# A two-layer retention/attention backbone: norm sums, norm parts and squares in another order, and X blocks loaded ahead of the first key weights

## The chip, the cores and the metric

The kernel runs on all 8 NeuronCores of one Trainium2 chip. Each core computes one of the 8 batch elements on its own, with the same program, and the cores exchange nothing. The time is the device time of the slowest core in microseconds (us). The engines are PE (TensorE), ACT (ScalarE), DVE (VectorE), POOL (GpSimd) and SP (SyncE); DMA transfers are issued from the queues of SP and POOL.

## What is computed

The reference is a backbone of two layers over 2048 latent tokens and a prefix of 256 context tokens, with 1024 channels:

```python
for l in range(2):
    mod_x = silu(c) @ w_ada[l] + b_ada[l]          # six vectors of 1024: shift, scale, gate, twice
    hx = rmsnorm(x, norm_mix[l]) * (1 + sc1) + sh1
    hc = the same for the context h, with c_ctx's vectors
    p = hx @ w_in[l]                               # retention q,k,v,gate | MLA q rank 256, kv rank 128, rope key | pooling
    ox = concat(retention_bidir(p), mla_attention(p), centred_pooling(p)) @ w_out[l]
    x = x + g1 * ox
    x = x + g2 * square(relu(modulate(rmsnorm(x), sh2, sc2) @ w_ff1[l])) @ w_ff2[l]
    # layer 0 alone does the same to the context, which layer 1 still reads as keys and values
return rmsnorm(x, norm_final)
```

Inputs and output are float32; the kernel's products are bfloat16 with float32 sums.

## The kernel before

X stays in on-chip memory, channels on partitions: 8 chunks of 128 channels by 2304 tokens. The tokens are cut into five blocks: block 0 is the context (256 columns), blocks 1 to 4 are 512 columns each. Layer 0 works on all five, layer 1's queries and MLP on blocks 1 to 4.

**Stages of a layer.** The token mix (keys, values, retention states, latent projections, pooling, retention outputs), attention (8 heads by block, exponentials on ACT), and the MLP. The MLP is cut into 8 groups of 512 hidden channels. A job is one group of one block: `f1`, 4 slices of 8 matmuls each (H times W1), whose relu ACT writes to `rl` (two buffers) and whose square, the activation, DVE writes to `h1`; and `f2`, 8 slices of 4 matmuls, each added to X by one update on DVE. `f2` of a job runs after `f1` of the next one. Layer 0 has 40 jobs, layer 1 has 32.

**The norms.** Each block's norm takes four steps. `G`: ACT squares X into `sqn`, two chunks at a time, four instructions (two blocks' squares in attention are DVE's). `E`: 8 matmuls of `sqn` by ones sum them on PE, and two instructions on ACT (Ln, Exp) make the roots in `rsn`. `P`: eight parts, DVE multiplies a chunk of X by scale and root into `tmp` or `tmpn` (two buffers each), and ACT adds the shift and writes H. There is one `sqn`, so a block's squares wait for the sums of the one before. A block's first product needs its last part.

**What sets the order.** The functions `mix_plan`, `attention_plan` and `mlp_plan` write out one list of steps for each stage, and `merge` lays several lists into one another evenly. All five engine programs walk the same list and each takes from it what is its own; so a step's place in the list is its place on every engine's queue, and an engine whose turn it is waits there, whatever stands behind. Step `A` is the product of one 512-column slice of `w_ada` (the modulation), `W` an output projection slice of attention, `T` a transpose of attention's output through PSUM bank 7, copied to `mixA`, and `F` a part of the final norm that goes out by DMA. PSUM banks are given out in turn (`r % 8`, `r % 7`); a product waits until its bank has been read.

**Loads.** The first weights of layer 0 (`first_weights`), the slices of `w_ada` and the MLP's W1 and W2 are issued from POOL's queue in program order; a wait there holds all that is behind it. X, the tables and the rope blocks are issued from SP's queue. Slices of `w_ada` for layer 1 have two buffers (`wadaB`), and are issued two to each of the groups 3 to 7, behind that group's W1 and W2.

The change touches `mix_plan` (line 79), `mlp_plan` (line 221), `transposes` and `projection` of PE (743, 754), ACT's MLP loop, DVE's MLP loop with a new helper `activated`, and the first loads of POOL and SP.

## Time and profile before

| | us |
|---|---|
| median of 3 runs | 2377.03 (2373.45 to 2482.9) |
| the profiled execution | 2379.07 |
| its span on the slowest core (core 5) | 2377.5 |
| spans of the 8 cores | 2364.7 to 2377.5 |

| engine | busy us | share of span | instructions |
|---|---|---|---|
| PE | 2013.1 | 85% | 14778 |
| DVE | 1197.9 | 50% | 2032 |
| ACT | 1111.5 | 47% | 1370 |
| POOL | 187.8 | 8% | 243 |

The span is the time from the first to the last instruction of a core; the execution's own time is 1.6 us longer. A busy share is an average over stages: attention lies from about 386 to 684 us and from 1555 to 1856 us, the MLPs from about 699 to 1293 us and from 1872 to 2360 us. The chain that ended last goes through PE for 69% of the span, ACT 10%, DVE 9%, DMA 5%.

### The profile page before, as it was taken

The page shows a single profiled execution, that of the slowest core. Times are in us where ns is not written, and L with a number is a line of the kernel's source. Part 1 is how long each engine was busy: PE and PEld are TensorE (multiplying, and loading weights), DVE is VectorE, ACT ScalarE, POOL GpSimd, SP SyncE. Part 2 cuts the span into 40 slices and gives each one's busy share as a digit, 9 for nine tenths or more (in the row PEclk, how much of TensorE's full clock was granted, in tenths as well). Part 3 has the DMA queues.
Part 4 walks back from the last instruction along what each step waited for, and adds up shares of the span by engine and source line. Part 5 has one row for each costly group of instructions (what it writes and reads, how often), then busy time and mean ns, then how long its engine had stood idle before and what let it go on. Part 6 is the DMA issues. An engine that isn't in the chain of part 4 may idle for free.

```text
span 2377.5 us, 41130 instructions; the slowest of 8 cores (2364.7 to 2377.5 us)
## 1 busy us (share of the span) xinstructions
PE 2013.1 (85%) x14778; PEld 999.3 (42%) x14778; DVE 1197.9 (50%) x2032; ACT 1111.5 (47%) x1370; POOL 187.8 (8%) x243
## 2 busy tenths in 40 slices
PE   0678778999966999998996887789999779999996
PEld 0234333555533455554552333335555334444442
DVE  1455656222334666664665655642223456666657
ACT  2534346999874211112125433579998531111123
POOL 1012230000000000000000032300000000000000
PEclk9888989999987999998997998999999989999998
DMA  9523103420060443344100041120001412232004
GB/s 187 144 38 66 36 10 65 73 37 2 2 107 5 74 64 59 57 71 72 18 10 1 28 85 37 25 50 2 2 2 19 72 18 36 37 50 39 1 1 142
DMA packets 85953, 109.42 MB, mean 46 GB/s; under 512 B 8128, under 2 KB 62912, under 8 KB 85504
## 3 DMA queue, kind: packets, MB, share of 16 engines
q0 software_dynamic: 67968, 71.05, 19.9%
q1 hardware_dynamic: 17792, 35.75, 4.7%
q8 instruction: 127, 2.08, 0.4%
q14 instruction: 66, 0.54, 0.1%
HBM read 169.18 MB, written 8.39 MB: 75 GB/s over the span
## 4 chain that ended last, share of the span: by engine, by line
PE 69%; ACT 10%; DVE 9%; issue 7%; DMA 5%; POOL 1%; DVEq 0%; ACTq 0%; POOLq 0%; SPq 0%
PE psS L524 51%; PE psO L524 7%; ACT PT L884 6%; PE psT L524 6%; PE psO L804 4%; ACT sqn L884 2%; DVE X L468 2%; DMA wadaA<-w_ada 1%; DVE tmpn L1122 1%; DVE tmp L1122 1%; DMA rope<-ropeP 1%; DMA X<-xT 1%; DMA wadaB<-w_ada 1%; DVE psS L1093 1%; PE psS L699 0%
## 5 line engine op out<-in xcount | busy, mean ns | idle before, releaser
L884 ACT ACTIVATE PT<-psS 128x1536 bf16<-128x1536 f32 (+1 forms) x392 | 532.6, 1480 | 50.8 <-PE psS L524 47.6
L524 PE MATMUL psS<-H,W 128*128 128x512 bf16 (+1 forms) x1968 | 424.9, 372 | 14.4 <-ACT H L884 13.0
L524 PE MATMUL psS<-h,W 128*128 128x512 bf16 (+1 forms) x1976 | 430.8, 369 | 2.6 <-ACT rl L884 1.3
L468 DVE SCALAR_TENSOR_TENSOR X<-psS,modT,X 128x512 f32<-128x512 f32 (+1 forms) x573 | 400.9, 718 | 47.5 <-PE psS L524 21.1
L884 ACT ACTIVATE rl<-psS 128x512 f32<-128x512 f32 (+1 forms) x246 | 140.6, 572 | 589.8 <-PE psS L524 585.1
L1093 DVE TENSOR_TENSOR h<-rl 128x512 bf16<-128x512 f32 (+1 forms) x288 | 190.5, 663 | 371.5 <-ACT rl L884 371.5
L524 PE MATMUL psS<-qTh,kTm 128*128 128x512 bf16 (+1 forms) x1168 | 315.5, 378 | 29.3 <-ACT PT L884 22.7
L524 PEld LDWEIGHTS psS<-H,W 128*128 128x128 bf16 x1968 | 194.3, 99 | 231.0 <-issue 28.9
L524 PEld LDWEIGHTS psS<-h,W 128*128 128x128 bf16 x1976 | 193.7, 98 | 214.1 <-issue 6.5
L804 PEld LDWEIGHTS psO<-vaug,PT 128*128 128x128 bf16 x4640 | 188.7, 97 | 116.2 <-issue 45.4
L804 PE MATMUL psO<-vaug,PT 128*128 128x65 bf16 x4640 | 205.2, 193 | 18.4 <-DVE otok L1093 13.1
L1093 DVE TENSOR_TENSOR qTh<-psT,ropeQ 128x512 bf16<-128x512 f32 (+1 forms) x72 | 47.7, 662 | 267.1 <-PE psT L524 266.9
L524 PEld LDWEIGHTS psS<-qTh,kTm 128*128 128x128 bf16 x1168 | 88.0, 97 | 94.4 <-issue 48.0
L524 PE MATMUL psS<-sqn,ones 128*128 128x512 bf16 (+1 forms) x120 | 43.7, 533 | 90.8 <-ACT sqn L884 90.8
L468 DVE SCALAR_TENSOR_TENSOR X<-psT,modT,X 128x512 f32<-128x512 f32 (+1 forms) x92 | 65.6, 714 | 73.2 <-PE psT L524 71.5
L468 DVE SCALAR_TENSOR_TENSOR X<-psO,modT,X 128x512 f32<-128x512 f32 (+1 forms) x127 | 91.0, 717 | 13.0 <-PE psO L524 8.9
L884 ACT ACTIVATE H<-tmp,modT 128x512 bf16<-128x512 f32 (+1 forms) x72 | 49.9, 698 | 72.2 <-DVE tmp L1122 72.2
L524 PE MATMUL psO<-h,W 128*128 128x512 bf16 (+1 forms) x328 | 80.8, 369 | 0.7 <-DVE X L468 0.7
L884 ACT ACTIVATE H<-tmpn,modT 128x512 bf16<-128x512 f32 (+1 forms) x80 | 53.6, 678 | 59.4 <-DVE tmpn L1122 54.4
L1508 POOL DMA_DIRECT2D W<-w_ff x16 | 14.1, 881 | 844.8 <-DVE qTh L1093 421.7
L884 ACT ACTIVATE sqn<-X 128x1024 bf16<-128x1024 f32 (+1 forms) x76 | 72.0, 1000 | 15.1 <-DMA X<-xT 11.5
L524 PE MATMUL psO<-H,W 128*128 128x512 bf16 (+1 forms) x336 | 75.3, 367 | 0.0
(276 smaller groups left out, 1936.8 us busy)
## 6 DMA issues: line engine op xcount, KB each, us to landing
W<-w_ff POOLq DMA_DIRECT2D x32, 1024.0 KB, 8.8
wadaB<-w_ada POOLq DMA_DIRECT2D x12, 1024.0 KB, 14.3
X<-xT SPq DMA_DIRECT2D x4, 2048.0 KB, 16.4
rope<-ropeR SPq DMA_DIRECT2D x16, 512.0 KB, 3.6
outT<-ost SPq DMA_DIRECT2D x32, 256.0 KB, 2.5
wadaC<-w_ada POOLq DMA_DIRECT2D x6, 1024.0 KB, 8.3
wadaA<-w_ada POOLq DMA_DIRECT2D x4, 1024.0 KB, 25.1
rope<-ropeP SPq DMA_DIRECT2D x8, 512.0 KB, 3.8
```

The costliest lines, as they stand in the source:

```text
L468: return e.scalar_tensor_tensor(out=X[:, oc, t0:t0 + n], in0=src, scalar=mod(l, gvi, oc, 1 if bi == 0 else 0), in1=X[:, oc, t0:t0 + n], op ...
L524: return e.matmul(out, lhsT, rhs, start=start, stop=stop)
L804: o = e.matmul(psO[:, qt * 65:(qt + 1) * 65], PT[c % 3][:, j, qt * 128:(qt + 1) * 128], vaug[:, kt, h, :], start=first and qt == 0 and j = ...
L884: return e.activation(out=out, in_=in_, func=func, **kw)
L1093: return e.tensor_tensor(out=out, in0=a, in1=b, op=op)
L1122: e.scalar_tensor_tensor(out=tmp[c % 2][:, 0:n], in0=X[:, c, t0:t0 + n], scalar=A[:, l, c, w:w + 1], in1=rsn[bi % 2][:, 0:n], op0=ALU.mult ...
L1508: e.dma_start(out=W1[g % 3][:, :, :], in_=w1[:, :, g * 512:(g + 1) * 512]).then_inc(*s.up("W1%d" % (g % 3), (l, g), 16))
```

## The change

There are five edits.

1. Start. SP issues X of block 2 right behind block 1, ahead of the value weights, and block 3 where block 2 stood. POOL issues `Wk` and `Wvu` only when X of block 1 has landed, and `w_ada` slices 4 and 5 when block 3 has. In the plan of layer 0's token mix, block 1's whole norm and block 2's sums stand ahead of the first keys; `E` of blocks 3 and 4 stands ahead of `A` and behind the merged stage; `centre(0)` (value weights) follows block 1's parts.
2. Layer 1's token mix: block 3's sums move into the end of layer 0's MLP; block 4's squares stand beside block 0's keys, block 3's parts beside block 1's.
3. MLP, both layers: in each job a later block's squares (`G`) stand ahead of the parts (`P`) of the next; the first block's parts stand together ahead of the `W` slices. The same at the end, for the next layer's or the final norm.
4. The last block's copies to `mixA` are ACT's, not DVE's. Layer 1's `A` steps start two jobs later.
5. DVE's activation of slice f is done at the step of slice f + 1, that of slice 3 at the third update.

The name of the change also speaks of retention outputs in the old order; no line of the diff touches them.

ACT at layer 0's entry to the MLP, where block 1's last parts (`H<-tmp`, 512 columns), job 0's relus (`rl`, 256 columns) and block 2's squares (`sqn`) stand. Before:

```order
L884 ACTIVATE rl_155<-psS 128x256
L884 ACTIVATE H<-tmp_158,modT 128x512
L884 ACTIVATE H<-tmp_157,modT 128x512
L884 ACTIVATE rl_156<-psS 128x256
L884 ACTIVATE H<-tmp_158,modT 128x512
L884 ACTIVATE sqn<-X 128x1024
L884 ACTIVATE rl_155<-psS 128x256
L884 ACTIVATE sqn<-X 128x1024 x2
L884 ACTIVATE rl_156<-psS 128x256
L884 ACTIVATE sqn<-X 128x1024
L884 ACTIVATE rsn_170<-psS,epsb 128x512
L884 ACTIVATE rsn_170<-rsn_170 128x512
```

And now:

```order
L885 ACTIVATE H<-tmp_158,modT 128x256
L885 ACTIVATE sqn<-X 128x1024 x4
L885 ACTIVATE H<-tmp_157,modT 128x512
L885 ACTIVATE rl_155<-psS 128x256
L885 ACTIVATE H<-tmp_158,modT 128x512
L885 ACTIVATE H<-tmp_157,modT 128x512
L885 ACTIVATE rl_156<-psS 128x256
L885 ACTIVATE H<-tmp_158,modT 128x512
L885 ACTIVATE H<-tmp_157,modT 128x512
L885 ACTIVATE rl_155<-psS 128x256
L885 ACTIVATE H<-tmp_158,modT 128x512
L885 ACTIVATE H<-tmp_157,modT 128x512
```

The four squares stand together ahead of all eight parts of block 1; before, they stood behind them, and the roots of their block followed.

DVE in the next job, `f1` of block 1 with `f2` of block 0; `h` is the activation, `tmp` a norm part, `X` an update. Before:

```order
L1122 SCALAR_TENSOR_TENSOR tmp_157<-X,A_57,rsn_170 128x512
L1093 TENSOR_TENSOR h_154<-rl_156 128x512
L1122 SCALAR_TENSOR_TENSOR tmp_158<-X,A_57,rsn_170 128x512
L1093 TENSOR_TENSOR h_154<-rl_155 128x512
L1122 SCALAR_TENSOR_TENSOR tmp_157<-X,A_57,rsn_170 128x512
L1093 TENSOR_TENSOR h_154<-rl_156 128x512
L1122 SCALAR_TENSOR_TENSOR tmp_158<-X,A_57,rsn_170 128x512
L468 SCALAR_TENSOR_TENSOR X<-psS,modT,X 128x256
L1122 SCALAR_TENSOR_TENSOR tmp_157<-X,A_57,rsn_170 128x512
L468 SCALAR_TENSOR_TENSOR X<-psS,modT,X 128x256
L1122 SCALAR_TENSOR_TENSOR tmp_158<-X,A_57,rsn_170 128x512
L468 SCALAR_TENSOR_TENSOR X<-psS,modT,X 128x256
```

And now:

```order
L1101 TENSOR_TENSOR h_154<-rl_155 128x512
L1101 TENSOR_TENSOR h_154<-rl_156 128x512
L1101 TENSOR_TENSOR h_154<-rl_155 128x512
L468 SCALAR_TENSOR_TENSOR X<-psS,modT,X 128x256
L1130 SCALAR_TENSOR_TENSOR tmp_157<-X,A_57,rsn_170 128x512
L468 SCALAR_TENSOR_TENSOR X<-psS,modT,X 128x256
L1130 SCALAR_TENSOR_TENSOR tmp_158<-X,A_57,rsn_170 128x512
L1101 TENSOR_TENSOR h_154<-rl_156 128x512
L468 SCALAR_TENSOR_TENSOR X<-psS,modT,X 128x256
L1130 SCALAR_TENSOR_TENSOR tmp_157<-X,A_57,rsn_170 128x512
L468 SCALAR_TENSOR_TENSOR X<-psO,modT,X 128x256
L1130 SCALAR_TENSOR_TENSOR tmp_158<-X,A_57,rsn_170 128x512
```

The parts have left the activations of `f1` and stand between the updates of `f2`; the fourth activation stands two updates later than before.

PE in the MLP's seventh to ninth job, where layer 1's first modulation slice (`silc,wadaB`) stands. Before:

```order
L524 MATMUL psS<-H,W_148 128x512 x8
L524 MATMUL psO<-H,W_148 128x512 x8
L524 MATMUL psS<-H,W_148 128x512 x16
L524 MATMUL psS<-h_154,W_149 128x256 x8
L524 MATMUL psS<-silc,wadaB_159 128x2 x32
L524 MATMUL psS<-h_154,W_149 128x256 x4
L524 MATMUL psO<-h_154,W_149 128x256 x4
L524 MATMUL psS<-h_154,W_149 128x256 x16
```

And now:

```order
L524 MATMUL psO<-h_153,W_149 128x512 x4
L524 MATMUL psS<-h_153,W_149 128x512 x4
L524 MATMUL psS<-H,W_148 128x512 x32
L524 MATMUL psS<-h_154,W_149 128x512 x4
L524 MATMUL psO<-h_154,W_149 128x512 x4
L524 MATMUL psS<-silc,wadaB_159 128x2 x32
L524 MATMUL psS<-h_154,W_149 128x512 x20
L524 MATMUL psO<-h_154,W_149 128x512 x4
L524 MATMUL psS<-H,W_148 128x512 x32
```

The slice stood in the job that works on block 1's `f1` and block 0's `f2` (256 columns), and stands now two jobs later.

The diff:

```diff
--- before.py
+++ after.py
@@ -83,7 +83,7 @@
 
     out = []
     if l == 0:
-        out += norm_sums(0, "mix") + norm_parts(0, "mix") + [("G", 1, i, "mix") for i in range(4)]
+        out += norm_sums(0, "mix") + norm_parts(0, "mix") + norm_sums(1, "mix") + norm_parts(1, "mix") + norm_sums(2, "mix")
 
     def states(b):
         t = tiles_of(b)
@@ -98,16 +98,16 @@
             main.append(("L", "lk"))
         main += [("vu", b, tb) for tb in tiles_of(b)]
         if l == 0:
-            nrm = ([("E", b + 1, "mix")] + norm_parts(b + 1, "mix") if b < 4 else []) + ([("G", b + 2, i, "mix") for i in range(4)] if b < 3 else [])
+            nrm = norm_parts(b + 1, "mix") + [("G", b + 2, i, "mix") for i in range(4) if b < 3] if 1 <= b < 4 else []
         elif b == 0:
-            nrm = [("E", 3, "mix")] + norm_parts(3, "mix")
-        elif b == 1:
-            nrm = [("G", 4, i, "mix") for i in range(4)] + [("E", 4, "mix")]
+            nrm = [("G", 4, i, "mix") for i in range(4)]
         else:
-            nrm = norm_parts(4, "mix") if b == 2 else []
+            nrm = norm_parts(b + 2, "mix") if b < 3 else []
         out += merge(main, states(b - 1) if b else [], nrm)
+        if l == 1 and b == 1:
+            out.append(("E", 4, "mix"))
         if l == 0 and b in (1, 2):
-            out.append(("A", 3 + b))
+            out += [("E", b + 2, "mix"), ("A", 3 + b)]
     out += [("L", "cq"), ("L", "outp"), ("L", "ukv")]
 
     def shared(b):
@@ -226,7 +226,7 @@
     jobs = [(g, bi) for g in range(8) for bi in blocks]
 
     last = blocks[-1]
-    steps = merge([("T", last, 0), ("T", last, 1)] + [("W", last, oc) for oc in range(6)], norm_parts(blocks[0], "mlp"))
+    steps = [("T", last, 0), ("T", last, 1)] + norm_parts(blocks[0], "mlp") + [("W", last, oc) for oc in range(6)]
     ada = [] if final else [("A", j) for j in range(12)]
     for it in range(len(jobs) + (0 if final else 1)):
         main = []
@@ -237,11 +237,11 @@
         if it:
             main += [("f2", it - 1, oc) for oc in range(8)]
         other = []
+        if it + 2 < nb:
+            other += [("G", blocks[it + 2], i, "mlp") for i in range(4)]
         if it + 1 < nb:
             other += norm_parts(blocks[it + 1], "mlp")
-        if it + 2 < nb:
-            other += [("G", blocks[it + 2], i, "mlp") for i in range(4)]
-        if it >= nb and it % 2 == 0 and ada:
+        if it >= nb + 2 and it % 2 == 0 and ada:
             other.append(ada.pop(0))
         if not final and it == 6 * nb - 2:
             other.append(("B",))
@@ -249,14 +249,14 @@
             other.append(("C",))
         done = it - 2 - 7 * nb
         nm = "fin" if final else "mix"
+        if done >= 0:
+            other += [("G", blocks[done], i, nm) for i in range(4)]
         if done >= 1:
             other += [("F", blocks[done - 1], c) for c in range(8)] if final else norm_parts(blocks[done - 1], nm)
-        if done >= 0:
-            other += [("G", blocks[done], i, nm) for i in range(4)]
         steps += merge(main, other)
         if it + 2 < nb:
             steps.append(("E", blocks[it + 2], "mlp"))
-        if 0 <= done and (final or done < 3):
+        if 0 <= done:
             steps.append(("E", blocks[done], nm))
     if final:
         b, f2 = blocks[-2], [("f2", len(jobs) - 1, oc) for oc in range(8)]
@@ -741,6 +741,7 @@
             rel[b] = [("act", ("ln", nm, bi))]
 
         def transposes(l, bi, half):
+            copier = "act" if bi == 4 else "dve"
             nq = BLK[bi][1] // 128
             if half == 0:
                 e.wait_ge(*s.at("dve", ("Nb", l, bi)))
@@ -749,7 +750,7 @@
                 for qt in range(nq):
                     o = tr(psT[:, (p * nq + qt) * 128:(p * nq + qt + 1) * 128], otok[(bi + 1) % 2][:, qt, (2 * half + p) * 128:(2 * half + p + 1) * 128])
             o.then_inc(*s.up("pe", ("T", l, bi, half)))
-            rel[7] = [("dve", ("T", l, bi, half))]
+            rel[7] = [(copier, ("T", l, bi, half))]
 
         def projection(l, bi, oc, b):
             n = BLK[bi][1]
@@ -757,7 +758,7 @@
                 e.wait_ge(*s.at("Woutm", l))
             free(b)
             if oc == 0:
-                e.wait_ge(*s.at("dve", ("T", l, bi, 1)))
+                e.wait_ge(*s.at("act" if bi == 4 else "dve", ("T", l, bi, 1)))
             for p in range(4):
                 o = mm(bank(b, 0, 128, 0, n), Wout_m[:, p, oc * 128:(oc + 1) * 128], mixA[:, p, 0:n], p == 0, p == 3)
             o.then_inc(*s.up("pe", ("W", l, bi, oc)))
@@ -1068,6 +1069,13 @@
 
             jobs, steps = MPLAN[l]
             for st in steps:
+                if st[0] == "T":
+                    _, bi, half = st
+                    n = BLK[bi][1]
+                    if half == 0:
+                        e.wait_ge(*s.at("pe", ("W", l, bi - 1, 7)))
+                    e.wait_ge(*s.at("pe", ("T", l, bi, half)))
+                    act(mixA[:, 2 * half:2 * half + 2, 0:n], psT[:, 0:2 * n].rearrange("p (a i) -> p a i", a=2), AF.Copy).then_inc(*s.up("act", ("T", l, bi, half)))
                 if st[0] in ("P", "G", "E"):
                     nm = st[2] if st[0] == "E" else st[3]
                     nm = (nm, 1 if nm == "mix" else l)
@@ -1167,6 +1175,14 @@
             e.wait_ge(*s.at("pe", ("W", l, bi, oc)))
             xup(e, l, 2, oc, bi, bank(b, 0, 128, 0, BLK[bi][1])).then_inc(*s.up("dve", ("W", l, bi, oc)))
 
+        def activated(l, jobs, it, f):
+
+            n = BLK[jobs[it][1]][1]
+            if f == 0 and it >= 2:
+                e.wait_ge(*s.at("pe", ("f2", l, it - 2, 7)))
+            e.wait_ge(*s.at("act", ("rl", l, it, f)))
+            tt(h1[it % 2][:, f, 0:n], rl[f % 2][:, 0:n], rl[f % 2][:, 0:n], ALU.mult).then_inc(*s.up("dve", ("h1", l, it, f)))
+
         def squares(l, bi, i):
 
             t0, n = BLK[bi]
@@ -1189,7 +1205,7 @@
                     continue
                 if op == "P":
                     part(("mix", l), st[1], st[2], tmpn)
-                    if l == 0 and st[1] == 0 and st[2] == 7:
+                    if l == 0 and st[1] == 1 and st[2] == 7:
                         centre(0)
                     continue
                 if op == "scan":
@@ -1345,10 +1361,9 @@
                     squares(l, st[1], st[2])
 
             jobs, steps = MPLAN[l]
+            pending = None
             for st in steps:
-                if st[0] == "T":
-                    channels(l, st[1], st[2])
-                elif st[0] == "W":
+                if st[0] == "W":
                     attended(l, st[1], st[2], st[3])
                 elif st[0] == "P":
                     part((st[3], l if st[3] == "mlp" else 1), st[1], st[2], tmp2 if st[3] == "mlp" else tmpn)
@@ -1362,14 +1377,14 @@
                         ada_a(1, 0)
                         ada_a(1, 1)
                 elif st[0] == "f1":
-                    _, it, f, b = st
-                    n = BLK[jobs[it][1]][1]
-                    if f == 0 and it >= 2:
-                        e.wait_ge(*s.at("pe", ("f2", l, it - 2, 7)))
-                    e.wait_ge(*s.at("act", ("rl", l, it, f)))
-                    tt(h1[it % 2][:, f, 0:n], rl[f % 2][:, 0:n], rl[f % 2][:, 0:n], ALU.mult).then_inc(*s.up("dve", ("h1", l, it, f)))
+                    if pending:
+                        activated(l, jobs, *pending)
+                    pending = st[1:3]
                 elif st[0] == "f2":
                     _, it, oc, b = st
+                    if pending and (pending[0] == it or pending[1] == 3 and oc >= 2):
+                        activated(l, jobs, *pending)
+                        pending = None
                     e.wait_ge(*s.at("pe", ("f2", l, it, oc)))
                     if jobs[it][0] and oc == 0:
                         e.wait_ge(*s.at("dve", ("fx", l, it - len(QB[l]), 7)))
@@ -1489,11 +1504,12 @@
         load("perm", 0, perm[:, :], perm_d)
         for j in range(4):
             ada(0, j)
+        e.wait_ge(*s.at("X1", 0))
         first_weights(0)
         load("bands", 0, bands[:, :], bands_d)
-        for j in (4, 5):
-            e.wait_ge(*s.at("X%d" % (j - 2), 0))
-            ada(0, j)
+        e.wait_ge(*s.at("X3", 0))
+        ada(0, 4)
+        ada(0, 5)
         for l in range(2):
             mix(l)
             if l == 0:
@@ -1580,9 +1596,10 @@
         load_x(0)
         e.wait_ge(*s.at("wada03", (0, 3)))
         load_x(1)
+        load_x(2)
         load_values(0)
         e.wait_ge(*s.at("Wu", 0))
-        load_x(2)
+        load_x(3)
         for l in range(2):
             before = ("dve", ("Wv", l))
             for q in ("k", "p", "q"):
@@ -1591,7 +1608,6 @@
                     e.dma_start(out=rope[:, :, :], in_=(ropeP_d if q == "p" else ropeR_d)[bi - 1].rearrange("p (a t) -> p a t", a=2)).then_inc(
                         *s.up("rope", (l, q, bi), 16))
                     if l == 0 and q == "k" and bi == 1:
-                        load_x(3)
                         load_x(4)
                     before = ("dve", ("p2", l, bi) if q == "p" else (q + "2", l, bi, 1))
             e.wait_ge(*s.at("pe", ("S", l, 4, 1, 1)))
```

## Rows read from the trace of the kernel before

**Rows 1.** Waits, whole span: engine, line, whom it waited for; total us, times, longest.

```profile
PE psS L524 <- ACT sqn L884: 90.8, 10, 18.5
PE psO L524 <- ACT sqn L884: 12.4, 2, 8.5
```

**Rows 2.** Timeline, layer 0's MLP entry: start us, us, instructions [idle before <- releaser].

```profile
698.83 3.65 PE L524 MATMUL psS<-H,W 128*128 128x256 bf16 x32 [0.95 <-DVE tmp L1122]
713.25 3.57 PE L524 MATMUL psS<-sqn,ones 128*128 128x512 bf16 x8 [10.77 <-ACT sqn L884]
716.62 1.97 PE L524 MATMUL psO<-H,W 128*128 128x512 bf16 x8
...
741.45 3.20 PE L524 MATMUL psS<-H,W 128*128 128x512 bf16 x8
...
768.28 3.62 PE L524 MATMUL psS<-H,W 128*128 128x512 bf16 x16
...
787.43 9.24 PE L524 MATMUL psS<-H,W 128*128 128x512 bf16 x32 [5.17 <-ACT H L884]
```

**Rows 3.** Groups of instructions: operation, shapes, count | busy us, mean ns | idle before.

```profile
L468 DVE SCALAR_TENSOR_TENSOR X<-psS,modT,X 128x512 f32<-128x512 f32 (+1 forms) x573 | 400.9, 718 | 47.5 <-PE psS L524 21.1 <-issue 0.2
L1093 DVE TENSOR_TENSOR h<-rl 128x512 bf16<-128x512 f32 (+1 forms) x288 | 190.5, 663 | 371.5 <-ACT rl L884 371.5
L1122 DVE SCALAR_TENSOR_TENSOR tmp<-X,A,rsn 128x512 f32<-128x512 f32 (+1 forms) x72 | 50.8, 714 | 0.0
L1163 DVE COPY mixA<-psT 128x1024 bf16<-128x1024 bf16 (+1 forms) x18 | 11.9, 662 | 15.6 <-PE psT L527 15.6
```

**Rows 4.** Timeline, two places on DVE in that entry.

```profile
748.20 0.69 DVE L1093 TENSOR_TENSOR h<-rl 128x512 bf16<-128x512 f32 x1 [1.40 <-ACT rl L884]
...
760.93 2.06 DVE L468 SCALAR_TENSOR_TENSOR X<-psS,modT,X 128x512 f32<-128x512 f32 x3
```

**Rows 5.** Timeline, layer 1's MLP entry.

```profile
1871.82 7.07 PE L524 MATMUL psS<-H,W 128*128 128x512 bf16 x32 [2.69 <-ACT H L884]
...
1890.74 2.00 PE L524 MATMUL psO<-H,W 128*128 128x512 bf16 x8
...
1916.67 2.68 PE L524 MATMUL psS<-H,W 128*128 128x512 bf16 x8
...
1936.61 8.07 PE L524 MATMUL psS<-H,W 128*128 128x512 bf16 x24 [5.17 <-ACT H L884]
```

**Rows 6.** Timeline, end of layer 0's MLP and start of layer 1's token mix.

```profile
1235.90 5.34 PE L524 MATMUL psS<-H,W 128*128 128x512 bf16 x24
...
1258.73 3.57 PE L524 MATMUL psS<-H,W 128*128 128x512 bf16 x14
...
1285.58 5.09 PE L524 MATMUL psS<-h,W 128*128 128x512 bf16 x20
...
1304.15 1.91 PE L524 MATMUL psS<-H,Wk 128*128 128x256 bf16 x16
```

**Rows 7.** Waits of PE from 790 to 1150 us.

```profile
PE psS L524 <- DMA wadaB<-w_ada: 10.3, 1, 10.3
```

**Rows 8.** Timeline, the kernel's start.

```profile
47.90 0.95 ACT L884 ACTIVATE H<-tmpn,modT 128x256 bf16<-128x256 f32 x2 [0.24 <-DVE tmpn L1122]
...
56.81 3.89 ACT L884 ACTIVATE sqn<-X 128x1024 bf16<-128x1024 f32 x4 [7.96 <-DMA X<-xT]
...
81.81 1.94 PE L524 MATMUL psT<-H,Wk 128*128 128x512 bf16 x8
...
103.19 3.57 PE L524 MATMUL psS<-sqn,ones 128*128 128x512 bf16 x8 [6.91 <-ACT sqn L884]
```

**Rows 9.** Windows: us, busy PE, PEld, DVE, ACT, POOL (count); clock, DMA share, GB/s.

```profile
57.00:60.00 3.00, 0.00 (x0) 0.00 (x0) 0.37 (x1) 3.00 (x4) 0.00 (x0) 1.00 1.05 381
815.00:850.00 35.00, 35.00 (x237) 18.25 (x235) 19.44 (x33) 7.16 (x12) 2.02 (x3) 1.00 0.38 61
```

**Rows 10.** Timeline, ScalarE's last squares but one block.

```profile
2345.13 3.90 ACT L884 ACTIVATE sqn<-X 128x1024 bf16<-128x1024 f32 x4
```

## The prediction

> **What bounds the kernel now.** I read the cores first (the slowest spans 2377.5 us), then TensorE's (PE's) waits over the whole span, then the timeline wherever one of those waits is long. Two facts carry the argument. In the middle of the MLP PE has no idle time: from 815 to 850 us it is busy for all 35.00 us at a granted clock of 1.00, its upper level of 2.4 GHz [rows 9]. Nothing that reorders ScalarE and VectorE can shorten that. Over the whole span, however, PE waits 90.8 + 12.4 = 103.2 us for `sqn`, the squares that a block's norm is summed from [rows 1]. The timeline puts those waits at the stage edges, where a norm must be ready before its block's first product. So the question is how much of the edges goes, and what is late next.
>
> Names: a job is one block's `f1` (4 slices, 32 matmuls) with the preceding job's `f2` (8 slices, 32 matmuls). 32 matmuls of 512 columns take 7.07 us at full pace [rows 5], 6.9 from start to start, so a whole job needs 13.9. VectorE (DVE) starts its updates every 0.66 us (three in 2.06) [rows 4]; an update of X plus a norm part is 1.32.
>
> **Layer 0's entry to the MLP.** Before, the jobs' `f1` start at 698.83, 716.62, 741.45, 768.28 and 787.43 [rows 2]. ScalarE (ACT) squares a block only after the norm parts of the block before it. Those parts go slowly, because DVE stops for each activation: 1.40 us before `h<-rl` in a job's first half [rows 4]. With squares first, the sums find their squares done in every job, and what is late next is the last norm part (H). I follow that chain.
> - Job 0: the two copies of `mixA` go to ACT. DVE takes 0.66 for 1024 columns [rows 3]; ACT took 0.97 per 1024 for squares (3.89 for four) [rows 8], so about +0.3 each. The 0.95 wait for a norm part before `f1` goes [rows 2]. Start 698.5.
> - Job 1: `W` is finished by DVE near 699.8. Eight parts with three activations between them, ACT alternating H and relu, take 8.5. Start 708.4 (was 716.62).
> - Job 2: `f1` 7, first `f2` slice 0.8, then DVE alternates eight half-width updates (0.39) with eight parts (0.66) and one activation: 9.0; H 0.9. Start 726.1 (was 741.45).
> - Job 3: 7 + 1.2 + 8 x 1.32 + 0.66 + 0.9 = 20.3, and 1.7 for PE at its lower clock after a gap of about 4 us: 748.1 (was 768.28).
> - Job 4: roots 1.3, then 8 parts, 8 updates and 4 activations at 0.66 = 13.2, H 0.9, against PE's own 13.9 plus 1.7: 764 (was 787.43).
>
> That is 23 less. Bounds: 15 if each remaining gap costs as much again, 28 if the gaps vanish.
>
> **The clock's share.** After 5.17 us without work PE needed 9.24 us for 32 matmuls [rows 2], after 2.69 us 7.07 [rows 5]: a restart costs 2.2 or nothing. I charge 1.7, nearer the first, for each gap of some 4 us that I leave in. The Trainium skill, TensorE: Matmul & The Clock Gate, section "HAM oscillation — how this bites in real kernels", speaks against the change here: it says a kernel that keeps interrupting PE with short waits pays the slow clock after each of them. By it even the gaps of 2 to 3 us (ahead of job 1 in both entries, and ahead of the last sums and the last job) would be charged, 4 x 2.2 = 8.8 us, and the sum would be 2311; by the 7.07 row it is the 2302 below.
>
> **Layer 1's entry.** Four blocks, so two `sqn` waits. Starts before: 1871.82, 1890.74, 1916.67, 1936.61 [rows 5]. All eight parts ahead of `W` cost ACT and DVE nothing on PE's path and remove the 2.69 wait: 1869.7. Then the same chains: eight parts and three activations, 1881; 20.3, 1901.3; PE's 13.9 plus 1.7 or DVE's 15.4, 1917. That is 19; I take 18, bounds 12 and 22.
>
> **End of layer 0's MLP and layer 1's first keys.** Before: 1235.90, 1258.73, 1285.58 and the first key product at 1304.15 [rows 6]: three sums, each behind squares that follow eight parts. After: job at 1235.9, 13.9 of product and 1.7 of sums, 1251.5; again 15.6, 1267.1; 7 for the last `f2`. Squares of block 3 start when its last update is in, some 3 us after PE's last slice of that job, and end near 1276.6. The parts of block 2 are held behind them on ACT, so the bank of the first key product is free near 1283: 21 earlier. Given back: block 3's eight parts now run beside block 1's keys (0.66 each on DVE, 5.3), covered mostly by PE's own 12 us there, and four squares (3.9) on ACT ahead of the first raw keys. I take 19, bounds 12 and 24. DVE is the cover; were it full, all 5.3 would show.
>
> **The modulation slices.** Layer 1's `ada` starts two jobs later (`it >= nb + 2`). The eleventh now meets its weights: PE waited 10.3 us for `wadaB` [rows 7], because that transfer is issued behind the loads for g=7 and its product stood in the next job. It missed its weights by 10.3 us; two jobs, 2 x 13.9 = 27.8 us, are more. POOL's later slices and W loads are held up to two jobs longer, with five jobs to spare. Gain 10.3 and a restart of 2.2: 12.5, bounds 10 and 13.
>
> **The start.** The first X block's parts end on ACT at 48.85 [rows 8]. Squares of block 1 waited until 56.81 for X. Now X of block 1 is moved ahead of `Wk` and `Wvu`; alone at 381 GB/s, the highest rate [rows 9], 2.1 MB takes 5.5 us, at half of that 11, so it lands at 47 to 53. I take 48: all 16 DMA engines are free for it. Squares to 52.7, sums 3.6, roots 1.3, eight parts 6.8, squares 3.9, sums 3.4: first keys at 72.5 (were ahead of that sum), block 1's keys at 78 (81.81 before [rows 8]), with two roots ahead. In the next stage parts start at once; the squares that PE waited 6.91 for come 7 earlier. `A 4` and `A 5` now stand behind the sums, 0.95 each on the path. Gain 6; bounds -2 (X lands at 53 and `Wvu` behind it delays the values) and 10.
>
> **The tail.** The final norm's parts of block 1 no longer fill DVE's free time in `f1` but alternate with updates: the last X update before the squares at 2345.13 [rows 10] comes 1.3 later. Loss 1.3, bounds 0 and 3. The third part of the change's name, retention outputs, is in no line of the diff: 0.
>
> **Sum.** 23 + 18 + 19 + 12.5 + 6 - 1.3 = 77.2. The profiled execution's own time is 2379.07, 2.0 above the median of 2377.03; 2379.1 - 77.2 = 2301.9, I say 2302. All small ends: 15 + 12 + 12 + 10 - 2 - 3 = 44, 2335. All large: 28 + 22 + 24 + 13 + 10 = 97, 2282.
>
> **Rivals.**
> - DVE becomes the bound of the edges. For: X and part alternate at 1.32 against PE's 0.87 per slice. Against: DVE's 1.40 stops go. If half of the three edges' 60 is given back, 2332. Chance 0.14.
> - The start loses: X arrives late and the keys stand behind the sums of block 2 on PE's queue. Were it +8 instead of -6: 2316. Chance 0.08.
> - Slower: the activation a step behind. `rl` has two buffers and `h<-rl` now waits for the next `f1` step or the third update. If that made relu, and so PE's bank, late once in each of the 64 steady jobs by one activation and two updates (3 x 0.66 = 2.0 us [rows 3, 4]), it would cost 128: 2430. It turns the sign from 1.2 us per job. Against: relu of step f needs the activation of f-2, which is still done one step earlier, and DVE is busy only 19.44 of 35 us [rows 9]. Chance 0.04.
> - The change hardly reaches PE, because the sums are only replaced by equal waits for H: 2360. Chance 0.04.
> - The forecast: 0.70.
>
> This kernel's measurement tells about 2% from no change, so faster means under 2329.5. Forecast and late start fall there nearly whole, the DVE rival for a third: 0.83; same 0.13; slower 0.04. The range leaves out 0.1 above and below: 2280 to 2336.
>
> **What the next profile would show.** Right: PE's waits for `sqn` fall from 103 to under 30 us, those for H rise to some 10; no wait for `wadaB`; layer 0's jobs 0 to 4 start within 66 us instead of 88.6; block 1's keys at 78; the middle of the MLP as before, busy all the time. Wrong: idle time of PE before `f1` or `f2` in 815 to 1050 us (activation lag), `H` waits over 30 us (DVE the bound), or first keys after 80 us. A job interval of over 21 us in the entries would say that the DVE chain is longer than I added up.

## The result

The changed kernel is faster. Compared with runs of the kernel before it takes 0.9737 of its time, interval 0.9695 to 0.9779. Its profiled execution took 2311.39 us (span 2309.8, core 5 again the slowest) against 2379.07: 67.7 less, where the forecast's sum was 77.2. That time lies in the range of 2280 to 2336. The median of its four runs, 2417.6 us, lies above the range, because two of the four ran in a disturbed state with a lower clock, which the comparison leaves out for both kernels. Against the sum the change came out 9.5 us short, and that is what the experiments are about.

Busy shares, from the page of the profile after: PE did the same work in a shorter span (85% before).

```profile
PE 2009.7 (87%) x14778; PEld 997.2 (43%) x14778; DVE 1191.5 (52%) x2028; ACT 1113.9 (48%) x1374; POOL 188.4 (8%) x243
```

PE's waits over the whole span, for `sqn`, for H and for the copies of `mixA`; these rows answer [rows 1] (engine, tile, line, whom it waited for; total us, times, longest):

```profile
PE psS L524 <- ACT sqn L885: 41.7, 5, 14.0
PE psS L524 <- ACT H L885: 23.9, 7, 5.5
PE psO L524 <- ACT sqn L885: 4.7, 1, 4.7
...
PE psO L524 <- ACT H L885: 3.6, 2, 3.4
PE psT L527 <- ACT mixA L885: 2.5, 2, 1.3
PE psS L524 <- ACT mixA L885: 2.5, 2, 1.3
```

Waits for `sqn` fell from 103.2 to 46.4 us, and 34.0 of what is left lies in the first 110 us, where it was 33.9 before. In exchange PE now waits 27.5 us for H in these rows (13.8 before). No row names `wadaB` any more.

Where the 67.7 us came from, on core 5 in both traces, each stage from one start of PE's instructions to another:

| stage (from, to) | before | after | gained | forecast |
|---|---|---|---|---|
| start to MLP job 0 of layer 0 | 698.83 | 694.83 | 4.0 | 6 |
| layer 0's entry: job 0 to job 5 | 104.59 | 87.95 | 16.6 | 23 |
| modulation: job 5 to job 38 | 432.48 | 419.13 | 13.4 | 12.5 |
| job 38 to the first keys of layer 1, and on to its MLP | 635.92 | 613.14 | 22.8 | 19 and 2.1 |
| layer 1's entry: job 0 to job 4 | 81.33 | 70.20 | 11.1 | 16 |
| job 4 to the end | 424.3 | 424.5 | -0.2 | -1.3 |

(The forecast had 18 for layer 1's entry with the 2.1 us by which its job 0 starts earlier; they stand in the row above it here.) Two rows carry the shortfall: the entries, 6.4 + 4.8 = 11.2 us. The start misses 2, the rest is 3.7 better than forecast.

The table is core 5's, and in one row the cores differ. Layer 0's entry takes 87.7 to 88.0 us on all eight. Layer 1's entry takes 70.2 us on cores 1, 3 and 5, but 63.1 on the other five, where it took 80.7 to 80.8 before: these five gain 17.7 us, more than the 16 forecast. Of the 7.1 us between the two groups 1.4 are a longer wait ahead of job 1 (2.10 us for `h` on core 5, 0.74 on core 2), and 5.7 are TensorE's clock, as a row of core 2 below shows.

The timeline of layer 0's entry, to be read against [rows 2] (start, duration, instructions, in brackets PE's idle time before and whom it waited for):

```profile
694.83 3.66 PE L524 MATMUL psS<-H,W 128*128 128x256 bf16 x32
...
745.60 6.46 PE L524 MATMUL psS<-H,W 128*128 128x512 bf16 x16 [4.66 <-ACT H L885]
...
766.16 9.87 PE L524 MATMUL psS<-H,W 128*128 128x512 bf16 x32 [3.74 <-ACT H L885]
...
782.78 3.66 PE L524 MATMUL psS<-H,W 128*128 128x256 bf16 x32
```

From job 0, the jobs start after 8.8, 28.2, 50.8 and 71.3 us (before 17.8, 42.6, 69.5, 88.6); forecast were 9.9, 27.6, 49.6 and 65.5. Three steps are met within 1.2 us. The last is 5.8 late. Of its 20.6 us, 13.9 are PE's own, 3.74 are the wait for H at its end, and 2.8 are the slow clock behind the wait at its start: the first 16 matmuls of job 3 took 6.46 us, against 3.62 at full pace. (The 9.87 us for job 4's 32 matmuls, 7.07 at full pace, fall in the interval after it.) The same in layer 1, where the last interval is 20.6 against a forecast of 15.7. First core 5, then core 2:

```profile
1868.61 8.17 PE L524 MATMUL psS<-H,W 128*128 128x512 bf16 x24 [3.74 <-ACT H L885]
```

```profile
1864.02 5.34 PE L524 MATMUL psS<-H,W 128*128 128x512 bf16 x24 [3.75 <-ACT H L885]
```

The wait for H is the same on both. Behind it core 5 ran its 24 matmuls at a mean granted clock of 0.64, core 2 at 1.00. On core 2 the interval ahead of this job is 19.4 us, so the missing 3.7 us are there too; what core 2 is spared is the clock.

Why H is late there is to be seen on DVE and ACT, in the last microseconds of the job before (after's trace; `tmp` is a norm part, `X` an update of `f2`):

```profile
762.37 0.74 DVE L468 SCALAR_TENSOR_TENSOR X<-psO,modT,X 128x512 f32<-128x512 f32 x1
763.03 0.74 DVE L1130 SCALAR_TENSOR_TENSOR tmp<-X,A,rsn 128x512 f32<-128x512 f32 x1
763.69 0.74 DVE L468 SCALAR_TENSOR_TENSOR X<-psS,modT,X 128x512 f32<-128x512 f32 x1
763.87 0.72 ACT L885 ACTIVATE H<-tmp,modT 128x512 bf16<-128x512 f32 x1 [1.26 <-DVE tmp L1130]
764.35 0.74 DVE L1130 SCALAR_TENSOR_TENSOR tmp<-X,A,rsn 128x512 f32<-128x512 f32 x1
765.01 0.74 DVE L468 SCALAR_TENSOR_TENSOR X<-psS,modT,X 128x512 f32<-128x512 f32 x1
765.19 0.72 ACT L885 ACTIVATE H<-tmp,modT 128x512 bf16<-128x512 f32 x1 [0.60 <-DVE tmp L1130]
```

The eighth part needs nothing of `f2`, yet stands behind its seventh update on DVE's queue. PE's last `f2` matmuls are over at 762.4; updates and parts, in turn at 1.32 us a pair, still follow, and the next `f1` needs the last part. PE's `f2` slices come every 0.87 us, and with five parts left among the updates DVE falls behind them. So in this order a job is PE's 13.9 plus this tail, set by DVE's pace over what its list leaves for the second half. Between 749 and 756 us, in the `f1` of the same job, DVE stood idle for 2.33 + 1.53 + 1.03 + 0.55 us.

### The profile page after: what moved, and what is told of

Its sections match the earlier page's. It is cut to its first block, busy times and chain, and to the rows that moved or that the text cites. A ratio compares the mean times of both kernels' runs of the same rounds, so it can differ in the third digit from the quotient of the medians.

```text
span 2309.8 us, 41130 instructions; the slowest of 8 cores (2296.7 to 2309.8 us)
## 1 busy us (share of the span) xinstructions
PE 2009.7 (87%) x14778; PEld 997.2 (43%) x14778; DVE 1191.5 (52%) x2028; ACT 1113.9 (48%) x1374; POOL 188.4 (8%) x243
## 4 chain that ended last, share of the span: by engine, by line
PE 73%; ACT 10%; DVE 8%; issue 6%; DMA 4%; POOL 1%; DVEq 0%; ACTq 0%; POOLq 0%; SPq 0%
PE psS L524 53%; PE psO L524 8%; PE psT L524 6%; ACT PT L885 6%; PE psO L805 4%; DVE X L468 2%; DMA wadaA<-w_ada 2%; DVE tmpn L1130 1%; ACT sqn L885 1%; DMA WpTf<-wpoolT 1%; ACT H L885 1%; DVE tmp L1130 1%; DMA X<-xT 1%; DVE kd L1101 0%; PE psT L527 0%
## 5 line engine op out<-in xcount | busy, mean ns | idle before, releaser
L468 DVE SCALAR_TENSOR_TENSOR X<-psS,modT,X 128x512 f32<-128x512 f32 (+1 forms) x579 | 405.8, 720 | 105.3 <-PE psS L524 85.0
L524 PE MATMUL psS<-H,W 128*128 128x512 bf16 (+1 forms) x1968 | 429.7, 375 | 22.8 <-ACT H L885 22.3
L524 PEld LDWEIGHTS psS<-qTh,kTm 128*128 128x128 bf16 x1168 | 87.8, 97 | 93.7 <-issue 47.5
L468 DVE SCALAR_TENSOR_TENSOR X<-psT,modT,X 128x512 f32<-128x512 f32 (+1 forms) x90 | 64.2, 713 | 70.3 <-PE psT L524 70.1
L885 ACT ACTIVATE H<-tmpn,modT 128x512 bf16<-128x512 f32 (+1 forms) x80 | 53.4, 678 | 59.2 <-DVE tmpn L1130 56.6
L885 ACT ACTIVATE sqn<-X 128x1024 bf16<-128x1024 f32 (+1 forms) x76 | 73.5, 1002 | 12.4 <-DMA X<-xT 7.0
L885 ACT ACTIVATE rl<-psO 128x512 f32<-128x512 f32 (+1 forms) x42 | 24.0, 572 | 98.9 <-PE psO L524 98.9
```

The source lines that it names most:

```text
L468: return e.scalar_tensor_tensor(out=X[:, oc, t0:t0 + n], in0=src, scalar=mod(l, gvi, oc, 1 if bi == 0 else 0), in1=X[:, oc, t0:t0 + n], op ...
L524: return e.matmul(out, lhsT, rhs, start=start, stop=stop)
L885: return e.activation(out=out, in_=in_, func=func, **kw)
```

## The experiments

"Before, ..." is the kernel before with that edit alone, "changed, ..." the changed kernel with one edit more, and "50%, ..." adds one edit to the kernel named "changed, steps over 50%". Ratios are to the kernel before, with 95% intervals; "us" is the ratio's distance from 1 times 2377. The two columns of entry lengths are from the traces of core 5, job 0 to job 5 in layer 0 and job 0 to job 4 in layer 1. Each ratio is to runs of the kernel before made beside it, which took about 2375 us in one series and 2384 in another; so a difference of medians can be off by some us, and where it departs from the ratios both are given. The 70.2 us of the changed kernel hold 7.1 us that five of its cores do not have.

| kernel | ratio | us | entry, layer 0 | entry, layer 1 |
|---|---|---|---|---|
| before | 1 | | 104.6 | 81.3 |
| the changed kernel | 0.9737 (0.9695 to 0.9779) | -62.5 | 88.0 | 70.2 |
| before, modulation later | 0.9948 (0.9934 to 0.9962) | -12.4 | 104.4 | |
| before, norm order | 0.9823 (0.9809 to 0.9837) | -42.1 | 93.7 | 75.6 |
| before, activation behind | 0.9893 (0.9874 to 0.9912) | -25.4 | 91.7 | 73.2 |
| changed, old start | 0.9752 (0.9732 to 0.9772) | -59.0 | | |
| changed, second X late | 0.9712 (0.9694 to 0.9729) | -68.5 | | |
| changed, no lag | 0.9754 (0.9736 to 0.9772) | -58.5 | 92.8 | 75.3 |
| changed, steps over 70% | 0.9618 (0.9605 to 0.9632) | -90.8 | 72.7 | 56.4 |
| changed, steps over 50% | 0.9550 (0.9532 to 0.9567) | -107.0 | 65.5 | 51.8 |
| 50%, no lag | 0.9697 (0.9675 to 0.9719) | -72.0 | 82.3 | 64.9 |
| 50%, parts first | 0.9657 (0.9642 to 0.9672) | -81.5 | 76.0 | 60.7 |
| 50%, keys ahead | 0.9591 (0.9577 to 0.9604) | -97.2 | | |
| changed, steps over 35% | 0.9609 (0.9592 to 0.9625) | -92.9 | 70.1 | 57.2 |

My theory after the first reading was that the place of a norm part on DVE's queue holds the entries; the rival, that the amount of DVE's work does.

### The modulation slices alone

```diff
-        if it >= nb and it % 2 == 0 and ada:
+        if it >= nb + 2 and it % 2 == 0 and ada:
```

> The kernel before with one line of the change: layer 1's modulation slices start two jobs later. By the forecast it is worth 12.5 us alone: 2379 - 12.5 = 2366.6, with no wait of PE for wadaB; the changed kernel's trace, from the start of MLP job 5 to that of job 38, is 13.4 us shorter than before's, which would be all of this edit. Rival: the slice's wait only hid a later one (W loads held up behind POOL's slices), and alone it gives under 5 us.

Measured: 0.9948, 12.4 us less, and 13.4 in the changed kernel's trace. The step holds, and the edit hardly depends on the others.

### The norm order alone, and the activation alone

Norm order (start, lag, `mixA` and modulation as before):

```diff
-        if it + 1 < nb: other += norm_parts(...)
         if it + 2 < nb: other += [("G", ...)]
+        if it + 1 < nb: other += norm_parts(...)
```

with the same at the MLP's end, the first parts ahead of `W`, layer 1's third sums in the MLP, and layer 1's token mix to match.

> The kernel before with the norm order alone: squares ahead of parts in the MLP's jobs, the first block's parts together ahead of W, and the next layer's sums inside the MLP's end; the activation is not a step behind, mixA stays DVE's, start and modulation as before. Theory A (the order of squares and parts is what pays, and the activation a step behind adds little): the changed kernel's trace gave 16.6 + 21.1 + 12.8 = 50.5 us at the three edges, so some 2329, and PE waits for sqn fall from 103 to under 45. Theory B (without the lag DVE stops 1.40 us for each activation among the parts, three per entry job, in 4 + 3 jobs): 7 x 3 x 1.4 = 29 us of it are missing, some 2358, with the loss as longer waits for H in the entries.

> The kernel before with DVE's activation a step behind and nothing else. Theory A: nothing beyond 3 us either way (2376 to 2380), since squares behind the parts still set the entries. Theory B (the stops of DVE set the parts, and so the squares behind them): the parts end up to 3 x 1.4 = 4 us earlier in each of 4 + 3 entry jobs and the sums with them, up to 29 us, 2350. The rival of the forecast that the lag delays relu in each of 64 jobs by 2.0 us would show here as 2500; the changed kernel's trace already has PE without idle time there, so I give it nothing.

Measured: 42.1 us and 25.4 us less. The norm order alone lies between its two theories, nearer A (42 us; A said 50, B 21). For the activation theory A fell and B holds: alone it gives 25 us, over a third of what the whole change gives. In the trace with the activation behind, PE waits for the same `sqn` as before, only for less time (70.5 + 14.5 us on its slowest core, 103.2 before), and the waits in layer 0's entry are 8.22, 6.81 and 4.89 us, where they were 10.77, 7.93 and 8.30:

```profile
708.17 3.32 PE L524 MATMUL psS<-sqn,ones 128*128 128x512 bf16 x8 [8.22 <-ACT sqn L884]
...
728.70 3.30 PE L524 MATMUL psS<-sqn,ones 128*128 128x512 bf16 x8 [6.81 <-ACT sqn L884]
...
750.71 3.57 PE L524 MATMUL psS<-sqn,ones 128*128 128x512 bf16 x8 [4.89 <-ACT sqn L884]
```

DVE's stops show on the row of the activation in the window from 695 to 800 us. Before (columns as in [rows 3]):

```profile
L1093 DVE TENSOR_TENSOR h<-rl 128x512 bf16<-128x512 f32 (+1 forms) x20 | 12.7, 639 | 51.3 <-ACT rl L884 51.3
```

and with the activation behind, nothing else changed:

```profile
L1093 DVE TENSOR_TENSOR h<-rl 128x512 bf16<-128x512 f32 (+1 forms) x24 | 14.4, 601 | 15.4 <-ACT rl L884 15.4
```

51.3 us of standing before `rl` became 15.4, and the parts behind them, the squares behind the parts and the sums came earlier. The two edits shorten the same chain: 10.9 and 12.9 us of layer 0's entry apart, 16.6 together.

### Without the activation behind

The changed kernel, each activation at the step of its own `f1`:

```diff
-                    if pending:
-                        activated(l, jobs, *pending)
-                    pending = st[1:3]
+                    activated(l, jobs, *st[1:3])
```

> The changed kernel with DVE's activation at its own step again; all else changed. The activation alone gave 26 us on the kernel before and the norms alone 42, where the change's three edges gave 50 with both: if the two overlap (both shorten the same chain from roots to last part), the activation is worth 50 - 42 = 8 us here: 2320. If it works as much as it did alone, 26: 2338. If nothing: 2312.

Measured: 0.9754, and a median of 2323.8 us against 2311 to 2314 for the changed kernel: 4 us more by the ratios, whose intervals overlap, and 11 by the medians. The entries in core 5's traces are 4.9 + 5.1 = 10 us longer. That is near the 8 I expected. But on the five cores whose layer 1 entry takes 63.1 us in the changed kernel, that entry alone is 12 us longer here (75.2 to 75.5), so how much the edit is worth within the change stays between 4 and some 15 us. The wait ahead of job 1 is the plainest place, 8.45 us for H where the changed kernel has 3.37:

```profile
709.69 3.57 PE L524 MATMUL psO<-H,W 128*128 128x512 bf16 x8 [8.45 <-ACT H L885]
```

### Parts early

Squares and parts of the entry jobs get their places in the first 70%, then 50%, of the job's steps. In the changed kernel:

```diff
+def early(main, other, w):
+    tagged = [((i + 0.5) / len(main), 0, i, step) for i, step in enumerate(main)]
+    tagged += [((i + 0.5) / len(other) * w, 1, i, step) for i, step in enumerate(other)]
+    return [t[3] for t in sorted(tagged, key=lambda t: t[:3])]
...
-        steps += merge(main, other)
+        steps += early(main, other, 0.7) if it + 1 < nb else merge(main, other)
```

> The changed kernel with one more edit: in the entry jobs of both MLPs squares and parts are spread over the first 70% of a job's steps, not all of it, so that the last part stands behind the update of f2's fourth slice, not its seventh. Theory A (what is left of the entries is the place of the last part on DVE's queue): PE's waits for H in the entries (17.3 us in layer 0, 8.4 in layer 1) nearly vanish, and with them the slow restarts, 2 to 2.8 us each for seven gaps: 15 to 35 us less than the changed kernel, 2277 to 2296. Theory B (DVE's work itself is the bound, 20 instructions of 0.66 us a job against PE's 13.9): at most 5 us less, since the same parts and updates then end no earlier, and PE waits for bank reads (DVE X) in place of H.

> The kernel with squares and parts of the entry jobs over the first 70% of the steps, here over the first 50%, so that the last part stands among the first updates of f2. Theory A (it is still the last part's place that PE waits for; 8.2 us of waits for H in layer 0's entry and 4.1 in layer 1's): 3 to 10 us less, 2278 to 2285. Theory B (DVE and ACT are full there, so the parts now hold up activations and relus): waits for rl or h take the place of those for H, 2286 to 2300.

Measured: 2288.0 and 2275.2 us, 0.9618 and 0.9550. Theory A in both, and at 50% the gain is larger than it said (13 us, not 3 to 10). With 50%, PE's rows of layer 0's entry on core 5 are:

```profile
710.92 1.89 PE L531 MATMUL psS<-sqn,ones 128*128 128x512 bf16 x8 [0.53 <-DVE X L475]
712.64 1.89 PE L531 MATMUL psS<-H,W 128*128 128x512 bf16 x8
...
728.18 3.62 PE L531 MATMUL psS<-H,W 128*128 128x512 bf16 x16
...
742.00 7.07 PE L531 MATMUL psS<-H,W 128*128 128x512 bf16 x32
```

The wait of 3.74 us ahead of job 4 is gone, and the 32 matmuls behind it take 7.07 us, not 9.87. DVE carries the same work: 30.00 us of instructions in these 40, PE all 40 at a granted clock of 1.00 (windows: us, busy PE, PEld, DVE, ACT, POOL; clock, DMA share, GB/s):

```profile
695.00:730.00 35.00, 31.98 (x157) 15.46 (x155) 27.38 (x47) 29.74 (x46) 0.87 (x1) 0.95 0.15 22
730.00:770.00 40.00, 40.00 (x203) 19.68 (x202) 30.00 (x46) 12.14 (x22) 1.63 (x2) 1.00 0.41 66
```

So the amount of DVE's work was not the bound of the entries; its order was. ACT is near full now, 29.74 of 35 us. The 50% kernel beats both kernels: 0.9550 of the time before, 37 us less than the changed one by the medians and 44 by the ratios.

### How early, and in which order

Three edits of the 50% kernel, each alone: the activation at its own step again (the diff above); the eight parts ahead of the four squares, as they stood before; and 35% in place of 50%.

```diff
-        if it + 2 < nb: other += [("G", ...)]
         if it + 1 < nb: other += norm_parts(...)
+        if it + 2 < nb: other += [("G", ...)]
```

```diff
-        steps += early(main, other, 0.5) if it + 1 < nb else merge(main, other)
+        steps += early(main, other, 0.35) if it + 1 < nb else merge(main, other)
```

> The kernel with squares and parts over the first 50% of an entry job's steps, and DVE's activation at its own step again. In the changed kernel the activation a step behind was worth some 9 us, without parts early. Theory A (it matters where parts stand among activations, and now they nearly all do): at least those 9 us, 2284 or more, up to 2304 if DVE stops 1.4 us three times in each of seven jobs; PE's waits for H and sqn in the entries come back. Theory B (once the last part stands early, a job has 7 us of f2 as slack and the stops are hidden): within 3 us of the same kernel with the lag, 2273 to 2278.

> The kernel with both over the first 50% of an entry job's steps, but in the old order, the eight parts ahead of the four squares. Theory A (the order of squares and parts is what the entries hang on): the sums at the end of the job wait for squares again, and each block loses several us, 2285 to 2300. Theory B (what counts is only that both have their place before the last updates, in whichever order): the squares end by the middle of f2 either way and the parts even earlier, 2272 to 2278.

> Squares and parts of the entry jobs over the first 35% of the steps, after 100% (the changed kernel, about 2312), 70% (2288) and 50% (2275). Theory A (what counts is where the last part stands against PE's next need of H): at 50% only 3.0 us of waits are left in layer 0's entry and none for H in layer 1's, so at most 3 us more, 2272 to 2276. Theory B (in front of f2 DVE has 7 to 9 us of free time for 5.3 us of parts and 2.6 of activations, ACT 5.8 of H, 3.9 of squares and 2.4 of relus, 12.1 in all, so the crowd now delays relu and the bank that PE needs): new waits of PE for rl in seven jobs, 1 to 3 us each, 2280 to 2296.

Measured: 2304.4, 2297.0 and 2284.9 us. Theory A in the first two: by the medians the 50% kernel loses 29 us without the activation behind and 22 without squares first, so it needs both. With the activation at its own step the parts are held again (DVE stops of 2.37, 1.68 and 1.40 us in job 1), and what is late next are relu, the bank reads and the sums:

```profile
719.06 0.69 DVE L1108 TENSOR_TENSOR h<-rl 128x512 bf16<-128x512 f32 x1 [1.40 <-ACT rl L892]
719.10 0.60 PE L531 MATMUL psS<-h,W 128*128 128x256 bf16 x4 [1.59 <-ACT rl L892]
...
721.62 0.60 PE L531 MATMUL psS<-h,W 128*128 128x256 bf16 x4 [1.92 <-DVE X L475]
...
723.33 3.31 PE L531 MATMUL psS<-sqn,ones 128*128 128x512 bf16 x8 [1.12 <-DVE X L475]
```

With the parts first PE stands before the sums again, 7.71 us in job 0 and 3.35 in job 1, though no longer before the last:

```profile
706.83 3.57 PE L531 MATMUL psS<-sqn,ones 128*128 128x512 bf16 x8 [7.71 <-ACT sqn L892]
...
724.54 3.44 PE L531 MATMUL psS<-sqn,ones 128*128 128x512 bf16 x8 [3.35 <-ACT sqn L892]
...
742.12 1.89 PE L531 MATMUL psS<-sqn,ones 128*128 128x512 bf16 x8 [0.19 <-ACT sqn L892]
```

At 35% theory B holds, in a milder form: one wait for `rl` of 1.9 us in each entry, and entries 4.5 and 5.4 us longer than at 50%. By the ratios it is 14 us slower than 50%, and 70% is 16 us slower. Of the three, 50% is the best.

### The start

The changed kernel with the old start (plan, loads, and `centre(0)` after block 0's parts); then with the second X block issued only after the first has landed:

```diff
-        out += norm_sums(0, "mix") + norm_parts(0, "mix") + norm_sums(1, "mix") + norm_parts(1, "mix") + norm_sums(2, "mix")
+        out += norm_sums(0, "mix") + norm_parts(0, "mix") + [("G", 1, i, "mix") for i in range(4)]
...
-        load_x(2)
         load_values(0)
         e.wait_ge(*s.at("Wu", 0))
-        load_x(3)
+        load_x(2)
```

```diff
         load_x(1)
+        e.wait_ge(*s.at("X1", 0))
         load_x(2)
```

> The changed kernel with the old start: layer 0's token mix plan, the first loads and centre(0) as in the kernel before; all else changed. By the forecast the start is worth 6 us, so some 6 us more than the changed kernel: 2318. By the changed kernel's trace (block 1's keys at 83.5, 1.7 us later than before, yet attention 3.4 us earlier): 3 to 4 us more, 2315. Rival, that the new start loses in all and attention is earlier for another reason: the time is the changed kernel's or up to 2 us less, 2310 to 2312.

> The changed kernel, but SP issues X of block 2 (and the value weights behind it) only when X of block 1 has landed. Theory A (the two X blocks, 2.1 MB each and issued within 1.0 us, shared the DMA engines, so block 1 landed 12.6 us after its issue and not 7): X of block 1 lands at 47 to 48, the first sums are done at 53, block 1's keys stand at 78 as I had forecast, 5 us less than the changed kernel, 2306. Theory B (the rest of the DMA traffic or one queue's own pace sets 12.6 us): X of block 1 lands at 52 or later, nothing gained, and X of block 2 lands late, up to 5 us lost, 2311 to 2317.

Measured: 0.9752, 3.6 us more than the changed kernel, inside both intervals; 0.9712, nothing that can be told from it. The two were run beside each other and differ by 10 us. For the start the eight cores' traces say more. The first product of attention stands, as the mean of eight cores, at 381.6 us before, 379.4 in the changed kernel, 383.3 with the old start and 381.5 with the second X late. By these traces the new start gives 2 to 4 us, not 6; the times do not settle it. Theory A on the X blocks fell: alone, block 1 of X lands 8.8 to 12.3 us after its issue (SP's row with the wait in it, on core 5), no sooner than with block 2 beside it:

```profile
41.35 9.93 SPq L1580 DMA_DIRECT2D X<-xT  x2
```

In the changed kernel the pair is issued within 1.0 us, and on four cores (0, 3, 4, 6, issued by 39.9 us) the first squares need no wait for X; on the other four (issued at 40.9 to 41.9) they start at 53.4 to 54.0 us. Core 3 and core 5:

```profile
48.00 3.88 ACT L885 ACTIVATE sqn<-X 128x1024 bf16<-128x1024 f32 x4
...
53.61 3.89 ACT L885 ACTIVATE sqn<-X 128x1024 bf16<-128x1024 f32 x4 [3.51 <-DMA X<-xT]
```

On the early four block 1's keys stand at 76.9 to 79.4 us, on the late four at 83.2 to 84.3. The early four span 2296.7 to 2301.7 us, the late four 2302.7 to 2309.8, 8.0 more in the mean. Of these, 5.7 us are there when layer 0's MLP begins; most of the rest is layer 1's entry, slow on one early core and two late ones. The time is the slowest core's. Why the cores that issue 1 to 2 us later wait 3 us longer, no run here tells apart; that all eight fetch 2.1 MB at once would fit, but was not tried.

The last try was the 50% kernel with block 0's keys ahead of block 2's sums:

```diff
-        out += ... norm_parts(1, "mix") + norm_sums(2, "mix")
+        out += ... norm_parts(1, "mix")
...
+        if l == 0 and b == 0:
+            out.append(("E", 2, "mix"))
```

> The kernel with parts over the first 50% of an entry job's steps, and in the start the first keys and values (block 0) ahead of block 2's sums, not behind them. In the changed kernel PE waits 13 us for block 2's squares with block 0's keys (5.8 us of PE's work) queued behind. Theory A (that work fits into the wait, its weights landing 12 to 14 us after X of block 1): block 1's keys stand 3 to 5 us earlier and the time is 2270 to 2272. Theory B (ACT must now also copy keys and values among the squares, and waits there for weights that land late): sums of block 2 some 3 us later, which gives it all back, 2274 to 2277.

Measured: 2281.7 us, 0.9591: 6 us more than the 50% kernel by the medians, 10 by the ratios, more than B's price. Keys run at 63.85, but the sums of block 2 stand at 77.69 us on core 5 (71.25 in the 50% kernel), block 1's keys at 79.41 (79.58), and attention starts 4.4 us later in the mean of the cores. Where the 4.4 us arise between the two I have not followed up.

```profile
63.85 3.57 PE L533 MATMUL psS<-H,Wk 128*128 128x256 bf16 x16 [6.93 <-ACT H L894]
77.69 1.89 PE L533 MATMUL psO<-sqn,ones 128*128 128x512 bf16 x8 [1.78 <-ACT sqn L894]
79.41 1.89 PE L533 MATMUL psT<-H,Wk 128*128 128x512 bf16 x8
```

## Why the prediction was right, and where it was not

**What bounds.** Right: the middle of the MLP kept its pace (from 790 to 825 us PE is busy for all 35.00 us at 1.00), and the gain lies at the edges [rows 1, 9].

**The failed step: the last job of each entry.** I wrote for job 4 "8 parts, 8 updates and 4 activations at 0.66 = 13.2, H 0.9, against PE's own 13.9 plus 1.7" and took the larger. Right were the durations. Wrong was the comparison: it treats DVE's work as if it could all run beside PE's, but its second half waits for `f2` by its place in the list, so a tail of 3.7 us comes on top of PE's 13.9 and its restart, and the restart was 2.8, not 1.7. The term was 20.6 us and not 15.9, in layer 1 20.6 and not 15.7: 4.7 + 4.9 = 9.6 us, beside the 11.2 that the entries miss in all. The tail is there on all eight cores (the last interval of layer 1's entry is 19.4 us on the five that were spared the clock). The 70% and 50% kernels show its cause: they move nothing but the places of squares and parts, and at 50% the wait is gone.

**The restart, a term of the wrong size.** I charged 1.7 us for a gap of 4 and nothing for one of 2 to 3. After 3.37 us without work 8 matmuls took 3.57 us, not 1.89; after 2.73 us 3.53; after 2.10 us 2.98, and the next 24 were 0.65 slower (5.99 for 5.34). After 3.74 us 32 matmuls took 2.8 longer, after 4.66 us 16 did. So on core 5 these gaps cost 1.7 to 2.8 us each. Two misses are this term: the interval behind job 1 is 19.5 us for 17.7 in layer 0 and 22.1 for 20.3 in layer 1, over by what the gaps of 3.37 and 2.10 us ahead of job 1 cost. But the length of a gap does not fix its price. One of 2.69 us cost nothing [rows 5], nor did 1.69 us in the 70% kernel, while 1.88 us cost 1.4 without the activation behind (32 matmuls in 8.49 us), and 3.75 us cost nothing on core 2. What decides it no run here shows.

The Trainium skill's section "HAM oscillation — how this bites in real kernels" (TensorE: Matmul & The Clock Gate) has a kernel whose waits, about 3 to 5 us each, all end in the slow clock. The trace agrees for the gaps of 3.37 to 5.52 us in layer 0's entry and does not for the 3.75 us of core 2 in layer 1. That gaps of 2 to 3 us pay too was my own extension of it; 2.10 and 2.73 us did, 2.69 did not. The sum I gave by it, 2311, is the measured time by luck: of its 8.8 us, the gaps ahead of job 1 and of the last sums account for 5.1, and it holds nothing of the two tails of 3.7 us, which stages that came out better than forecast made good.

**The edges' mechanism.** Right that the sums find their squares done and that H is late next; the `sqn` waits fell to 46, not under 30, because the start kept 34.0 of them, and H's rose to 27.5, not some 10. The two tails are 7.5 of them; most of the rest stands ahead of jobs 1 to 3, where my own chain had gaps (job 1 forecast 9.9 us behind job 0, whose work is 5.2), so the 10 did not fit the working. Two intervals passed the 21 us that I had named as a sign of a longer chain: 22.5 us, for which I had 22.0 myself, and 22.1 in layer 1.

**Activation a step behind.** I gave it no gain of its own, only a rival's price of 2.0 us a job. There is none of that: PE does not wait for `f1` or `f2` in the middle. It was worth 25 us alone and about 10 within the change on core 5: DVE's 1.40 us stops [rows 4] I had seen, and took out of the entries' chains, but I never costed this edit by itself, so its share and its overlap with the norm order stand nowhere in the working.

**End of layer 0's MLP.** Right in its mechanism, and 2 us under the measured: the first keys stand 46.4 us after job 38 starts (47.1 forecast), and what I gave back beside block 1's keys did not show in full: the stage from job 38 to layer 1's MLP gained 22.8.

**Modulation.** Right: 12.5 forecast, 12.4 alone, 13.4 in the trace.

**The start.** Sign and place right, size 2 us too large on core 5. On four cores the forecast was met: X of block 1 was there by 48.0 to 48.9 us, and keys of block 1 stand at 76.9 to 79.4, where I had 78. On the other four, core 5 among them, X landed at 53.4 to 54.0 us, the late end of my 47 to 53, and the keys stand at 83.2 to 84.3. I had taken one landing time for all cores, and the slowest counts.

**`mixA` on ACT.** +0.3 each was right: waits of 1.26 us for the two copies, 0.9 before.

**The rivals.** DVE's amount of work as the bound (2332) is excluded by the 50% kernel, which does the same work in less time. The late start (2316) is near the number for another reason: the keys did come late, by 1.7 us on core 5, but that was made up before attention, and most of the missing time lay in the entries. The lag's 2430 and the 2360 of replaced waits did not come.
